# Delta rule: taps, sample keys and attention of VectorE in other places, ScalarE's casts after them

## The diff under test

Only the order of instructions and the places of TensorE's parts change; no instruction is added or dropped. VectorE's sample keys (`d_km`) and the zeroing of the state go from level 3 to the place after the scaling of `d_M`. The taps of stream 1 are spread over levels 1 to 3 (1, 1, 2), attention of the first value head goes from level 3 to level 4, the taps of stream 2 over levels 5 and 6 and chunk step 0 (1, 2, 1), those of stream 3 over steps 1 to 3 (1, 2, 1). On ScalarE the weight cast of tile 1 goes behind stream 0's Silu, stream 2's Silu into step 0, the evacuation of tile 3 with its cast into step 1, and the table load for the square root into step 2. TensorE does one part more ahead of level 1 and one fewer at level 2.

```diff
--- before.py
+++ after.py
@@ -1335,7 +1335,7 @@
                     38: 13, 39: 14, 40: 14, 41: 15, 42: 16, 43: 17, 44: 18, 48: 22}
         GDN_LAST.update({n: 8 for n in range(19, 32)})
 
-        LEVEL_PARTS = {1: (18, 19, 21), 2: (21, 22, 24), 3: (24, 25, 26), 4: (26, 27, 28), 5: (28, 29, 30),
+        LEVEL_PARTS = {1: (19, 20, 22), 2: (22, 23, 24), 3: (24, 25, 26), 4: (26, 27, 28), 5: (28, 29, 30),
                        6: (30, 31, 32)}
         SEQ_PARTS = ((32, 33, 34, 35), (35, 35, 36, 37), (37, 38, 39, 40), (40, 41, 42, 42))
         QUADS = [slice(ROWS * q, ROWS * (q + 1)) for q in range(NROW)]
@@ -1462,7 +1462,7 @@
                 parts(12, 16)
 
 
-                parts(16, 18)
+                parts(16, 19)
 
                 def small_p(lv, v):
                     pe.wait_ge(gdn["t"].sem, gdn["t"].at(s, after(lv - 1, v)))
@@ -1613,7 +1613,7 @@
         def act_gdn(act, occ):
             b = base["gdn", 0]
 
-            def conv_in(T, par, tilenum, first):
+            def conv_in(T, par, tilenum, first, split_done=False):
 
                 act.wait_ge(tile_done.sem, tile_done.at(T))
                 if not first:
@@ -1623,7 +1623,8 @@
                 act.copy(d_xp[:, XS0:XPW].rearrange("p (s n) -> p s n", s=STREAMS)[:, :, HIST:],
                                 gem[:, par, 1, SEQ - HALF:HALF].rearrange("p (s n) -> p s n", s=STREAMS))\
                    .then_inc(evacuated[par].sem, evacuated[par].by)
-                act_split(act, T, par)
+                if not split_done:
+                    act_split(act, T, par)
 
             def conv_out(j, tilenum, freed=None):
                 act.wait_ge(conv_step.sem, conv_step.at(tilenum, 3))
@@ -1670,7 +1671,7 @@
                     T = gdn_tile(hf, i, j, last)
                     if j < 4:
                         if not last:
-                            conv_in(T, j % 2, s * 4 + (4 + j), False)
+                            conv_in(T, j % 2, s * 4 + (4 + j), False, split_done)
                         return
                     act.wait_ge(tile_done.sem, tile_done.at(T))
                     if not last:
@@ -1707,8 +1708,10 @@
                         ins = act.activation(d_dt[:, unit(v, t), :], pair[v][:, col(t)], ACT.Exp,
                                              bias=num("ngc", t, v))
                     ins.then_inc(gdn["dt"].sem, gdn["dt"].by)
-                tile_out(4 if last else 1)
+                tile_out(4 if last else 1, split_done=not last)
                 conv_end(0)
+                if not last:
+                    act_split(act, gdn_tile(hf, i, 1, last), 1)
                 conv_end(1)
                 tile_out(2)
                 for v in range(2):
@@ -1718,12 +1721,9 @@
                     for q in QUADS:
                         ins = act.copy(d_U[q, units(v), q], c_U[q, v, :, :])
                     ins.then_inc(gdn["ex"].sem, gdn["ex"].by)
-                conv_end(2)
 
                 act.wait_ge(gdn["y_mm"].sem, gdn["y_mm"].at(s, product(LEVELS - 1, 1)))
                 act.dma_start(d_sin, gdn_s[s]).then_inc(d_sld.sem, d_sld.by)
-                tile_out(3)
-                root_table(act)
 
                 def squares(t):
                     for v in range(2):
@@ -1753,9 +1753,14 @@
                         new_values(t)
                         act.wait_ge(gdn["att"].sem, gdn["att"].at(s, 1))
                         from_state(t)
+                        conv_end(2)
                     else:
                         from_state(t)
                         new_values(t)
+                        if t == 1:
+                            tile_out(3)
+                        if t == 2:
+                            root_table(act)
                         squares(t - 1)
                 from_state(PT)
                 new_values(PT)
@@ -1881,6 +1886,12 @@
                 for v in range(2):
                     dve.tensor_tensor(d_M[:, units(v), :], tiles5(pair[0]), bc(d_hq[:, 1, :, v], P), ALU.mult)\
                        .then_inc(gdn["kk"].sem, gdn["kk"].by)
+                dve.wait_ge(gdn["kq"].sem, gdn["kq"].at(s, 1))
+                dve.tensor_tensor(
+                    d_km, d_kq[:, :, SEQ:TOK].unsqueeze(1).broadcast_to([P, 2, 2, P]),
+                    cs[:, C_PCOL:C_PCOL + 2 * P].rearrange("p (r n) -> p r n", r=2).unsqueeze(2)
+                      .broadcast_to([P, 2, 2, P]), ALU.mult).then_inc(gdn["km"].sem, gdn["km"].by)
+                dve.memset(d_s, 0.0).then_inc(gdn["s_zero"].sem, gdn["s_zero"].by)
 
                 def small_mask(lv, q=slice(0, P)):
                     m = cs[q, C_MASK + lv * ROWS:C_MASK + (lv + 1) * ROWS]
@@ -1945,19 +1956,12 @@
                     cut(lv, 1)
                     merge(lv, 0)
                     merge(lv, 1)
-                    if lv == 3:
-                        dve.wait_ge(gdn["kq"].sem, gdn["kq"].at(s, 1))
-                        dve.tensor_tensor(
-                            d_km, d_kq[:, :, SEQ:TOK].unsqueeze(1).broadcast_to([P, 2, 2, P]),
-                            cs[:, C_PCOL:C_PCOL + 2 * P].rearrange("p (r n) -> p r n", r=2).unsqueeze(2)
-                              .broadcast_to([P, 2, 2, P]), ALU.mult).then_inc(gdn["km"].sem, gdn["km"].by)
-                    if lv == 3:
-                        dve.memset(d_s, 0.0).then_inc(gdn["s_zero"].sem, gdn["s_zero"].by)
+                    if lv < 4:
+                        convolve(1, ((0,), (1,), (2, 3))[lv - 1])
+                    elif lv == 4:
                         attention(0)
-                    if lv in (1, 2):
-                        convolve(1, range(2 * lv - 2, 2 * lv))
-                    if lv in (4, 5):
-                        convolve(2, range(2 * lv - 8, 2 * lv - 6))
+                    else:
+                        convolve(2, ((0,), (1, 2))[lv - 5])
 
                 def key_ends(t):
                     dve.wait_ge(gdn["kt"].sem, gdn["kt"].at(s))
@@ -2014,8 +2018,9 @@
                     less_old(t)
                     if t == 0:
                         attention(1)
-                    if t in (1, 2):
-                        convolve(3, range(2 * t - 2, 2 * t))
+                        convolve(2, (3,))
+                    else:
+                        convolve(3, ((0,), (1, 2), (3,))[t - 1])
                     if t == 3:
                         less_old(PT)
                         decay_stream(0)
```

## What the kernel has to compute

```python
xp = jnp.concatenate([conv_hist, qkv], axis=1)
conv = xp[:, 0:t] * conv_w[0]
for j in range(1, GDN_CONV):                      # 4 taps
    conv = conv + xp[:, j:j + t] * conv_w[j]
qkv = jax.nn.silu(conv)
...
# per chunk; S is the 128 x 128 state of a head
m = where(strict, (kb @ k.T) * decay, 0)
w, u = triangular_solve(eye + m, [kb * exp(gcum), v * beta])
v_new = u - w @ S
att = (q @ k.T) * decay
o = (q * exp(gcum)) @ S + att @ v_new
S = exp(g_last) * S + k_end.T @ v_new
```

## Baseline

| | |
|---|---|
| time, median of 3 runs | 3117.94 us (3117.39 to 3119.15) |
| profiled execution, its own time | 3116.46 us |
| its span | 3114.7 us |
| granted TensorE clock, mean | 0.987 |
| TensorE busy | 2997.3 us (96%) |
| VectorE busy | 1282.9 us (41%) |
| ScalarE busy | 982.9 us (32%) |
| GpSimd busy | 995.8 us (32%) |

### Its profile

The page is one execution under the profiler, slowest core; times in us unless marked ns, Lnnn a source line. Parts: engine busy times, 40 slices in busy tenths (PEclk is TensorE's granted clock), DMA queues, the critical chain, the costliest instruction groups (busy, mean ns, idle before and its releaser), DMA issues.

```text
span 3114.7 us, 61127 instructions
## 1 busy us (share of the span) xinstructions
PE 2997.3 (96%) x25550; PEld 2862.9 (92%) x25550; DVE 1282.9 (41%) x2007; ACT 982.9 (32%) x1849; POOL 995.8 (32%) x452
## 2 busy tenths in 40 slices
PE   8999999999999999999999999999999979999997
PEld 8999997886999999999999988888988869999997
DVE  3222234334621213631212557777277756212135
ACT  2111126433411111411111455454345434211113
POOL 3333343221533333533333421121211105333332
PEclk9999999999999999999999989999999989999999
DMA  3222221222222222222222211211221102222222
GB/s 136 75 75 77 80 88 55 77 77 85 68 68 75 75 83 76 85 68 75 75 82 75 75 42 64 71 65 66 67 71 64 63 30 90 68 75 75 83 75 86
DMA packets 63472, 230.61 MB, mean 74 GB/s; under 512 B 8385, under 2 KB 12353, under 8 KB 59906
## 3 DMA queue, kind: packets, MB, share of 16 engines
q1 hardware_dynamic: 58050, 200.27, 19.3%
q10 hardware_dynamic: 5184, 26.74, 2.4%
HBM read 209.76 MB, written 17.22 MB: 73 GB/s over the span
## 4 chain that ended last, share of the span: by engine, by line
PE 81%; DVE 10%; issue 4%; ACT 4%; POOL 0%; DVEq 0%; ACTq 0%; POOLq 0%
PE gem L261 56%; PE gem L770 10%; PE gem L468 4%; PE msc L1479 1%; DVE work L634 1%; PE msc L755 1%; DVE work L1900 1%; DVE work L1802 1%; DVE msc L651 1%; PE msc L1471 1%; PE msc L1010 1%; PE gem L818 1%; DVE work L2003 1%; PE msc L1018 1%; PE msc L1566 1%
## 5 line engine op out<-in xcount | busy, mean ns | idle before, releaser
L317 POOL TENSOR_TENSOR wl<-raw,wh 128x1024 fp32r<-128x1024 f32 x312 | 782.0, 2506 | 1878.1 <-ACT wh L289 1861.4
L289 ACT CAST wh<-raw 128x1024 fp32r<-128x1024 f32 x302 | 317.0, 1050 | 1357.6 <-PE gem L261 1337.3
L261 PE MATMUL gem<-xh,wl 128*128 128x320 f32 x2592 | 590.8, 309 | 0.0
L261 PE MATMUL gem<-xh,wh 128*128 128x320 f32 x2592 | 590.5, 309 | 0.3 <-POOL wl L317 0.3
L261 PE MATMUL gem<-xl,wh 128*128 128x320 f32 x2592 | 590.4, 309 | 0.0
L261 PEld LDWEIGHTS gem<-xh,wh 128*128 128x128 f32 x2592 | 433.6, 188 | 0.5 <-issue 0.5
L261 PEld LDWEIGHTS gem<-xh,wl 128*128 128x128 f32 x2592 | 433.3, 188 | 0.0
L261 PEld LDWEIGHTS gem<-xl,wh 128*128 128x128 f32 x2592 | 433.2, 188 | 0.0
L388 DVE TENSOR_TENSOR work<-work,gem 128x640 f32<-128x640 f32 x85 | 69.8, 822 | 848.0 <-PE gem L261 818.9
L770 PE MATMUL gem<-xh,wh 128*128 128x320 f32 x1056 | 271.6, 339 | 9.8 <-DVE xh L2110 9.4
L261 PE MATMUL gem<-hh,wh 128*128 128x320 f32 x1216 | 277.1, 309 | 0.9 <-DVE hl L1249 0.9
(11 more groups left out here) (314 smaller groups left out, 4136.3 us busy)
## 6 DMA issues: line engine op xcount, KB each, us to landing
raw<-wstream SPq DMA_DIRECT2D x368, 512.0 KB, 3.5
work<-gdn_s ACTq DMA_DIRECT2D x8, 1024.0 KB, 5.0
gdn_s_out<-work ACTq DMA_DIRECT2D x8, 1024.0 KB, 5.5
work<-gla_s ACTq DMA_DIRECT2D x4, 1024.0 KB, 5.5
gla_s_out<-work ACTq DMA_DIRECT2D x4, 1024.0 KB, 3.9
x<-x_in SPq DMA_DIRECT2D x2, 1280.0 KB, 8.0
y_out<-x SPq DMA_DIRECT2D x16, 160.0 KB, 1.8
gdn_p_out<-work ACTq DMA_DIRECT2D x8, 128.0 KB, 5.9
```

What stands on the lines that cost most here:

```text
L261: mm = pe.matmul(gem[:, par, s, 0:HALF], w, r[:, k, s * HALF:(s + 1) * HALF], start=(k == 0 and n == 0), stop=(k == kts - 1 and n == 2))
L289: act.copy(wh[:, par, :], raw[:, par, :]).then_inc(hi_ready.sem, hi_ready.by)
L317: pool.tensor_tensor(wl[:, par, :], raw[:, par, :], wh[:, par, :].bitcast(F32), ALU.subtract)\
```

## Expected

It took TensorE as the bound in seven of eight heads, only its waits for VectorE or ScalarE being winnable: 9.6 + 5.1 - 5.1 - 2 + 1 = 8.6 us at most, taken as 7, giving 3111 us (3104.5 to 3118, 8 in 10).

## On the chip

The edit hardly moved the run time (+0.27%).

The time went from 3118.47 us (7 runs) to 3126.04 us (3125.29 to 3131.66, 7 runs): ratio 1.0027, 95% interval 1.0018 to 1.0036. The change made the kernel slower by about 8 us. The profiled execution took 3125.46 us.

What follows compares the result with a forecast made beforehand.

Steps and rivals of the forecast that it cites:

- The first should vanish: TensorE's wait for the level cuts (L1479), 4.8 us, goes because VectorE does two taps after level 3, not the sample keys.
- The second should vanish as well: TensorE's wait for the last level's copies (L1514), 4.8 us, goes because one tap, not two, stands ahead of level 6's copies.
- The third: Wait for the new values (L1566): 5.1 us won, 5.1 lost to a new wait before the first old-value subtraction.
- I allow an estimated 0.3 us per head: Chunk steps: 2 us lost as tile 3's later evacuation delays VectorE's tap and one more tap precedes the sample subtraction.
- may now meet GpSimd's subtraction: Level 4: attention may run beside GpSimd's subtraction, which stretches VectorE's operations; given as the reason for taking 7 us.
- the 1.6 us between 8.6 and 7: Margin between the summed gain, 8.6 us at most, and the 7 us taken, for attention possibly meeting GpSimd's subtraction.
- The last head, perhaps 1 us: The eighth head, without taps: moving the sample keys gives perhaps 1 us.
- The strongest way to the other side: Tile 3's later evacuation holds VectorE in chunk step 1 over 1.5 us per head; about 3125 us; slower: 0.09.
- its second half, the slipping copies: Part of the strongest way to the other side: level 4 and 5 copies slip too; no separate size given.

## Looking back

### Why the prediction was wrong

The prediction was 3111 us (3104.5 to 3118), faster by 7. Measured: 3126.04 us, slower by 8. Two losses of nearly one size did it, against gains of 8.0 us at level 6 and in chunk step 0. All are sums over the seven heads with tiles, from one profiled execution of each kernel.

The first is one instruction pair on VectorE, 8.4 us. The change puts ScalarE's weight cast that goes with tile 3 into chunk step 1, so GpSimd's 2.4 us subtraction, which the cast releases, runs exactly where VectorE scales the keys of step 2. There the longest single scaling went from 0.29 to 2.06 us, and TensorE took 6.31 us instead of 5.12 from the third to the fourth state product. With that cast done one step earlier the stage was back at 36.0 us (35.8 before, 44.2 after); the cast moved late by itself in the old kernel brought it to 44.8 us. Both are shown by stage. In the time of the whole kernel it is less clear: the early cast alone took 3124.09 us, the kernel with TensorE's part put back behind level 1 alone 3124.6 us, and both together 3117.05 us.

The second is the inverse, from the key products to level 6, which took 9.4 us longer. TensorE's gaps with no releaser there rose from 8.7 to 17.3 us, it waited 3.0 us for VectorE's copies of level 5, and three stretches of 3.4 us ran at a granted clock of 0.50; the waits for VectorE that were removed there are 5.1 us. TensorE's one part moved ahead of level 1, alone in the old kernel, made these levels 6.9 us longer and the kernel 3123.78 us, ratio 1.0019 (1.0009 to 1.0028). The new order of VectorE and ScalarE with TensorE's parts as before made them 6.7 us longer.

Step by step:

- *"The first should vanish", 4.8 us for the level 4 cuts.* This step failed, and by most: 4.8 us won were forecast, and the levels lost 9.4. The wait vanished, the time did not. With only the sample keys moved in the old kernel the wait fell from 4.8 to 0.6 us while TensorE's gaps without a releaser rose from 8.7 to 12.2 us, and the kernel took 3117.01 us, ratio 0.9995 (0.9985 to 1.0004). The prediction counted a semaphore wait as time that can be won in a stretch that has another limit just behind it. The rows that said so were in the profile before, 8.1 us of gaps without a releaser in the small products of the levels, and the sum left them out, as it did TensorE's moved part. Its size for the sample keys was wrong too: the 2.03 us were mostly a hold beside GpSimd's subtraction. Where that does not run they take 0.65 to 0.68 us, and once they had moved, attention was held in their place (1.97 to 2.74 us instead of 0.76).
- *"The second should vanish as well", 4.8 us at level 6.* Right: the stage fell by 5.6 us, and nothing came back there.
- *The third is "mostly a trade", 5.1 us won and 5.1 lost.* The mechanism was right, the loss was over-sized: the new wait is 0.36 us per head, not 0.7, and step 0 became 2.4 us shorter.
- *"I allow an estimated 0.3 us per head" for the chunk steps.* This step failed too. It allowed 2 us for the evacuation and the taps. The loss was 1.19 us per head in step 2 and 0.12 in step 3, together 9.2 us, and the first came from neither: in the old kernel with the cast alone moved, both stood at their old places. The prediction does not speak of the cast that moves with the evacuation, and it considered GpSimd's subtraction only for level 4.
- *Attention at level 4 "may now meet GpSimd's subtraction".* It does: its longest went from 0.82 to 2.82 us, and TensorE waits 3.0 us in all for the copies of level 5 behind it. It was named and only allowed for in the 1.6 us between 8.6 and 7.
- *The last head, perhaps 1 us.* From its key products to the end of the span it is 615.2 us before and 614.9 after.
- *The strongest way to the other side* gave 3125 us, nearly the measured time, but mainly by VectorE waiting for the evacuation in step 1. VectorE did wait there (3.25 us in one head), yet the stage from the second to the third state product is 43.5 us before and 43.6 after, so that wait is covered. That its time came close is luck; of its second half, the slipping copies, the 3.0 us at level 5 came true.

VectorE's hold agrees with the Trainium skill, "SBUF — State Buffer", section "SBUF: two separate sides", by which VectorE and GpSimd share a port pair under an exclusive lock: what starts second blocks until the first is done. The trace agrees: in all seven heads the held scaling, begun 0.4 us after GpSimd's operation, ends 0.1 us after its end.

What stays open: why the gaps grow. In the levels TensorE's idle time is 6.5 us of the 9.4 (gaps 8.6 more, VectorE's wait at level 5 3.0 more, removed waits 5.1 less); that the half clock makes up the other 2.8 us is argued from where it stands. The queue records and the positions of the gaps point to the supply of instructions, but no run changed the number of instructions in the levels, and of VectorE's and ScalarE's new order only the sample keys (levels 0.9 us longer) and the late cast (1.3 us) were moved alone, which leaves most of its 6.7 us untried. The costs do not add up: the moved part alone cost the levels 6.9 us, and taking it back from the full change returned 2.7. It is also not shown why the early cast alone brought the stage back and the kernel's time by only 2 us.

### What to carry to other kernels

Before a cast or load is moved to an "idle" place, follow what it sets off: here the moved cast itself delayed nothing, and the GpSimd operation that it releases held VectorE two engines further. When it must run, let it run beside a step in which TensorE has other work. Read what an operation costs where GpSimd is idle: if its time is mostly a hold beside GpSimd, moving it away hands the hold to the operation that takes its place. A removed wait is a gain only if no second limit stands in that stretch: rows of "issue" beside the semaphore wait can be such a limit, and one small run that removes the wait alone tells it.

### What the runs showed of the hardware

- The records fit a TensorE that uses up instructions faster than they arrive in streams of 32x32 matmuls; no run changed their number. At full density 80 matmuls and their 80 weight loads take 0.91 us; a level of two such groups and two parts of 12 instructions and 0.88 us each is 344 instructions in an estimated 3.6 us (2 x 0.91 + 2 x 0.88), so 256 instructions last an estimated 2.7 us, and 16 KB blocks came 3.4 to 3.9 us apart in the stretch read. All gaps of over 0.15 us in the levels ended 2.2 to 3.0 us after a block began to move, before and after. The Trainium skill, "Runtime: NRT & Kernel Launch", section "Instruction fetch mechanics", gives 256 instructions per 16 KiB block and calls the cost of crossing into the next one mostly hidden. The block size agrees with the packets; if these gaps are that cost, it is not hidden in these levels, where they are 8.7 us before and 17.3 us after.
- After a gap of 2.01 us in TensorE's stream, 1.2 us of work followed at full clock and then 3.4 us at a granted clock of 0.50, in which a part between two groups of 32x32 products (six matmuls of 320 columns) took 1.90 us instead of 1.07. Of the two other such stretches in the seven heads one came 2.2 us after a gap of 0.99 us, the other at the end of one of 1.76 us. The 18 other gaps had none, nor had any gap before, the longest 1.24 us.
- VectorE's scaling of a 128x128 tile takes 0.28 us alone and up to 2.24 us beside GpSimd's subtraction; the taps of 128x664, 0.91 us alone, went up to 2.93 us, before and after alike. What starts first is not held: attention begun 0.03 us ahead of the subtraction took 0.78 us, and the subtraction 2.99 us instead of 2.4.
